# A hybrid attention and mixture-of-experts layer: heads of the two shortest prompt tiles share an attention step

**Profile.** How to read it: one execution, slowest core, us unless ns; L and a number is a source line. 1 busy time by engine, 2 the same in 40 slices (tenths; PEclk the granted TensorE clock), 3 DMA queues, 4 the chain that set the end, 5 groups by cost and what they waited for, 6 DMA issues and landing times.

```text
span 1058.8 us, 13761 instructions
## 1 busy us (share of the span) xinstructions
PE 978.1 (92%) x4688; PEld 536.9 (51%) x4688; DVE 583.6 (55%) x1178; ACT 260.0 (25%) x583; POOL 274.7 (26%) x402
## 2 busy tenths in 40 slices
PE   3789999999987989999999999879999999999994
PEld 0344555555455655666777677455333344444331
DVE  1455555555566556557676666673644444444542
ACT  1232222222242222223232332103111111111210
POOL 4122222222240111011011000302444425444253
PEclk9789999999999889999999999879999999999997
DMA  9794443443153322112121101697889999999891
GB/s 314 284 407 171 152 152 143 152 152 118 54 183 73 115 88 78 72 70 96 35 90 40 51 20 41 282 387 257 339 335 356 365 413 370 367 363 350 333 336 53
DMA packets 69373, 213.35 MB, mean 202 GB/s; under 512 B 24747, under 2 KB 28478, under 8 KB 53942
## 3 DMA queue, kind: packets, MB, share of 16 engines
q1 hardware_dynamic: 46336, 181.82, 45.9%
q0 software_dynamic: 19440, 26.79, 7.4%
q10 hardware_dynamic: 3526, 3.85, 1.1%
HBM read 190.22 MB, written 65.97 MB: 242 GB/s over the span
## 4 chain that ended last, share of the span: by engine, by line
PE 62%; DMA 17%; DVE 9%; issue 5%; POOL 5%; ACT 1%; ACTq 1%; SPq 0%; DVEq 0%; POOLq 0%
PE bank L1173 14%; PE bank L1345 11%; DMA residual_scratch<-acc,ids 9%; PE bank L1126 8%; PE bank L1552 6%; PE bank L1287 6%; PE bank L1315 5%; PE bank L1578 3%; DMA xg<-ffn_input_scratch,ids 3%; PE bank L1254 2%; DMA out<-acc,ids 2%; PE bank L1138 2%; PE bank L1154 2%; DMA grope<-in_g_knorm 1%; PE bank L1184 1%
## 5 line engine op out<-in xcount | busy, mean ns | idle before, releaser
L1552 PE MATMUL bank<-WGU,xT 128*32 128x512 f32 (+2 forms) x832 | 190.5, 594 | 1.5 <-DVE xT L2596 1.1
L1173 PE MATMUL bank<-W_in,hT 128*128 128x512 f32 (+3 forms) x480 | 172.9, 543 | 3.3 <-DMA W_in<-in_w_in 3.3
L940 POOL TENSOR_SCALAR st<-st 128x1 f32<-128x1 f32 (+5 forms) x76 | 17.6, 231 | 504.2 <-DVEq L1930 219.0
L1173 PEld LDWEIGHTS bank<-W_in,hT 128*128 128x128 f32 (+1 forms) x480 | 80.1, 185 | 91.3 <-issue 84.5
L1552 PEld LDWEIGHTS bank<-WGU,xT 128*32 128x32 f32 (+2 forms) x832 | 69.7, 139 | 103.0 <-issue 103.0
L1345 PE MATMUL bank<-W_out,mT 128*128 128x512 f32 (+1 forms) x288 | 115.4, 564 | 0.1
L1578 PE MATMUL bank<-WD,hidT 128*32 128x512 f32 (+2 forms) x416 | 99.5, 604 | 2.7 <-DVE hidT L2612 2.7
L1315 PEld LDWEIGHTS bank<-vall,probT 128*128 128x128 f32 x616 | 76.9, 192 | 15.7 <-issue 14.6
L1287 PE MATMUL bank<-kT,qT 104*128 104x512 f32 (+5 forms) x224 | 80.3, 497 | 0.7 <-ACTq L1799 0.6
L2372 DVE COPY probT<-bank 128x512 f32<-128x512 f32 (+3 forms) x92 | 50.8, 552 | 54.6 <-PE bank L1126 47.7
L1315 PE MATMUL bank<-vall,probT 128*128 128x64 f32 (+1 forms) x616 | 78.9, 273 | 0.0
(11 more groups left out here) (316 smaller groups left out, 1309.7 us busy)
## 6 DMA issues: line engine op xcount, KB each, us to landing
WGU<-in_w_gate_e SPq DMA_DIRECT2D x32, 1024.0 KB, 9.2
WGU<-in_w_up_e SPq DMA_DIRECT2D x32, 1024.0 KB, 12.7
WD<-in_w_down_e SPq DMA_DIRECT2D x32, 1024.0 KB, 7.9
ada_w<-in_w_ada SPq DMA_DIRECT2D x24, 1024.0 KB, 7.7
kbuf<-k_scratch SPq DMA_DIRECT2D x12, 384.0 KB, 5.1
xbuf<-in_x_prompt SPq DMA_DIRECT2D x8, 512.0 KB, 3.7
W_in<-in_w_in SPq DMA_DIRECT2D x2, 2048.0 KB, 19.3
W_out<-in_w_out SPq DMA_DIRECT2D x1, 4096.0 KB, 20.6
```

Source lines behind the costliest of these rows:

```text
L1173: ins = mm(out, hT[:, place_of[t] % 2, k, :R], W_in[:, k, c0 + c.start:c0 + c.stop], start=(k == 0), stop=(k == KD - 1))
L1552: ins = mm(out[c:c + n], xT[:, k, c:c + n], WGU[LOADS.index(x) % SLOTS][:, :, k, :], start=(k == 0), stop=(k == KD - 1))
```

**Old kernel.**

| what | value |
|---|---|
| time, median of 3 runs | 1064.7 us (1061.47 to 1065.66) |
| profiled execution | 1060.52 us, span 1058.8 us |
| TensorE busy | 978.1 us, 92% of the span |
| VectorE busy | 583.6 us, 55% |
| ScalarE busy | 260.0 us, 25% |
| GpSimd busy | 274.7 us, 26% |
| scores of all tiles (L1287) | 224 matmul instructions, 80.3 us |
| probabilities times values (L1315) | 616 matmul instructions, 78.9 us |

**Reference program.**

```python
def chunk_causal_attend(q, q_pos, k, v, k_pos):
    s = jnp.einsum("bqhd,bkhd->bhqk", q.astype(jnp.float32), k.astype(jnp.float32)) * (QK_DIM ** -0.5)
    mask = (k_pos[None, :] // CHUNK) <= (q_pos[:, None] // CHUNK)
    s = jnp.where(mask[None, None], s, -jnp.inf)
    p = jax.nn.softmax(s, axis=-1)
    return jnp.einsum("bhqk,bkhd->bqhd", p, v.astype(jnp.float32)).astype(v.dtype)
...
    merged = jnp.concatenate([rms_norm(att, lw["g_out_attn"]), rms_norm(gm, lw["g_out_gmlp"])], axis=-1)
    return merged @ lw["w_out"], ckv_new, krope_new, v_rows
...
    x = x + gt_a * mix
    h = rms_norm(x, lw["g_norm_ffn"]) * (1 + sc_m) + sh_m
    x = x + gt_m * hier_moe(h, lw)
```

**Modification.** Steps of prompt tile 0 (s = 1) now take four heads and those of tile 1 (s = 2) two, with the scores of the heads side by side in one bank of 512 columns. One reduction gives the row maxima of all heads of a step, one more operation negates them; ScalarE still makes one exponential for each head; the transposes of a step fill one bank, and one copy moves them. The work beside the steps is gathered by the list SHARES. The preparation of tile 1 moves from the sixth step of s = 1 to the last step of s = 0, ScalarE's part of it from the seventh step of s = 1 to the first. GpSimd writes the query masks of s = 1 and s = 2 ahead of the key mask, and each later one ahead of a reciprocal root. The negated maxima alternate between two places.

```diff
@@ -544,9 +544,23 @@
 
         return ps[half * DEC:(half + 1) * DEC] if t == SAMPLE else ps[:]
 
+    def per_step(t):
+
+        return {SAMPLE: 2, 0: 4, 1: 2}.get(t, 1)
+
+    def side_by_side(t):
+
+        return t != SAMPLE and per_step(t) > 1
+
     def head_steps(s):
 
-        return H // 2 if seq[s] == SAMPLE else H
+        return H // per_step(seq[s])
+
+    SHARES = {(1, 0): (0, 1, 2), (1, 1): (3, 4, 5, 6, 7), (2, 0): (0,), (2, 1): (1, 2), (2, 2): (3, 4), (2, 3): (5, 6, 7)}
+
+    def shares(s, h):
+
+        return SHARES.get((s, h), (h,))
 
     STEPS = [(s, h) for s in range(len(seq)) for h in range(head_steps(s))]
     step_at = {sh: u for u, sh in enumerate(STEPS)}
@@ -554,7 +568,8 @@
 
     def heads_of(t, h):
 
-        return [(2 * h + j, j * DEC) for j in range(2)] if t == SAMPLE else [(h, 0)]
+        n = per_step(t)
+        return [(2 * h + j, j * DEC) for j in range(2)] if t == SAMPLE else [(n * h + j, j * nkeys(t)) for j in range(n)]
 
     def slot0(t):
 
@@ -568,36 +583,40 @@
         return PAST + DEC if t == SAMPLE else P * (t + 1)
 
     def blocks(t):
-        n = nkeys(t)
+        n = nkeys(t) * (per_step(t) if side_by_side(t) else 1)
         return [(b, min(P, n - P * b)) for b in range((n + P - 1) // P)]
 
     OUT_PARTS = [(0, 0, 3), (0, 3, 6), (0, 6, KD), (1, 0, 2), (1, 2, 4), (1, 4, 6), (1, 6, KD)]
-    sums = lambda s: 16 if s % 2 == 0 else 64
+    sums = lambda s: 52 if s == 2 else 16 if s % 2 == 0 else 64
+    minus_max = lambda s: 0 if s % 2 == 0 else 32
 
     VECTORS = {(0, 1): (0, 0), (0, 2): (0, 1), (0, 3): (0, 2), (1, 0): (1, 0), (1, 1): (1, 1), (1, 5): (1, 2)}
 
     RANK_STEP = 6
+    PREPARED = {(0, 1): 1, (0, 3): 2} | {(s, head_steps(s) - 3): s + 1 for s in range(2, LAST)}
+    PREPARED_ACT = {(0, 2): 1, (1, 0): 2} | {(s, head_steps(s) - 2): s + 1 for s in range(2, LAST)}
 
     def beside(s, h):
 
 
         work = []
-        if (s, h) in VECTORS:
-            work += [("vectors", *VECTORS[s, h])]
-        if s == 1 and h == 2:
-            work += [("fold", 0, 0)]
-        if s >= 2 and h < 3:
-            work += [("W_out", s - 2, 4 + h)]
-        if s and h == 3:
-            work += [("mT", s - 1, 0)]
-        if s and h >= 4:
-            work += [("W_out", s - 1, h - 4)]
-        if s >= 2 and h == 6:
-            work += [("h2T", s - 2, 0)]
-        if s >= 2 and h == 7:
-            work += [("router", s - 2, 0)]
-        if s < LAST and h == head_steps(s) - 3:
-            work += [("prep", s + 1, 0)]
+        for i in shares(s, h):
+            if (s, i) in VECTORS:
+                work += [("vectors", *VECTORS[s, i])]
+            if s == 1 and i == 2:
+                work += [("fold", 0, 0)]
+            if s >= 2 and i < 3:
+                work += [("W_out", s - 2, 4 + i)]
+            if s and i == 3:
+                work += [("mT", s - 1, 0)]
+            if s and i >= 4:
+                work += [("W_out", s - 1, i - 4)]
+            if s >= 2 and i == 6:
+                work += [("h2T", s - 2, 0)]
+            if s >= 2 and i == 7:
+                work += [("router", s - 2, 0)]
+        if (s, h) in PREPARED:
+            work += [("prep", PREPARED[s, h], 0)]
         if s == LAST and h == RANK_STEP:
             work += [("rankA", 0, 0)]
         return work
@@ -970,7 +989,7 @@
         def query_mask(s):
 
             t = seq[s]
-            if s >= 2:
+            if s >= 3:
                 g.wait_ge(s_heads, s - 1)
             g.wait_ge(s_rs, n_roots)
             g.tensor_scalar(qT[QK:KM, s % 2], bcast(first_rows[QK:KM].unsqueeze(1), [NT, H, P]),
@@ -1007,6 +1026,8 @@
             g.sem_inc(s_fold, 1)
 
         query_mask(1)
+        query_mask(2)
+        g.wait_ge(s_qmask, 2)
         do(g.memset(kT[QK:KM, 0, :], NEG))
         do(g.affine_select(out=kT[QK:KM, 0, :], in_=kT[QK:KM, 0, :], compare_op=ALU.is_ge, fill=0.0, base=-DEC, pattern=[[1, SEQ]], channel_multiplier=-P))
         do(g.affine_select(out=kT[QK:KM, 0, :], in_=kT[QK:KM, 0, :], compare_op=ALU.is_ge, fill=0.0, base=P - 1, pattern=[[-1, SEQ]], channel_multiplier=P))
@@ -1016,11 +1037,12 @@
             if s:
                 r = ROWS[seq[s - 1]]
                 rstd(st2[:r, 42:43], st2[:r, 42:43])
+            if 2 <= s < LAST:
+                query_mask(s + 1)
+                g.wait_ge(s_qmask, s + 1)
             if s >= 2:
                 r = ROWS[seq[s - 2]]
                 rstd(st2[:r, 41:42], st2[:r, 40:41])
-            if 1 <= s < LAST:
-                query_mask(s + 1)
         expert_order()
         rstd(st2[:, 42:43], st2[:, 42:43])
         early_bases()
@@ -1284,7 +1306,8 @@
                 m = min(512, n - c0)
                 out = psum[bank + c0 // 512]
                 for head, at in heads_of(t, h):
-                    ins = mm(out[at:at + R, 0:m], qT[:depth, s % 2, head, :R], kT[:depth, head, k0 + c0:k0 + c0 + m], start=True, stop=True)
+                    dst = out[:R, at:at + m] if side_by_side(t) else out[at:at + R, 0:m]
+                    ins = mm(dst, qT[:depth, s % 2, head, :R], kT[:depth, head, k0 + c0:k0 + c0 + m], start=True, stop=True)
             ins.then_inc(s_S[u % 2], 1)
 
         def PT(s, h):
@@ -1311,7 +1334,13 @@
             if h == 0 and s:
                 pe.wait_ge(s_Ofree, s)
             wide = len(heads_of(t, h)) * VD
-            for b, r in bl:
+            if side_by_side(t):
+                n = nkeys(t) // P
+                for i, (head, _) in enumerate(heads_of(t, h)):
+                    for b in range(n):
+                        ins = mm(psum[7][:, head * VD:(head + 1) * VD], probT[:, u % 2, i * n + b], vall[:, b, head * VD:(head + 1) * VD],
+                                 start=(b == 0), stop=(b == n - 1))
+            for b, r in [] if side_by_side(t) else bl:
                 ins = mm(psum[7][:, h * wide:(h + 1) * wide], probT[:r, u % 2, b], vall[:r, slot0(t) + b, h * wide:(h + 1) * wide],
                          start=(b == 0), stop=(b == len(bl) - 1))
             if h == head_steps(s) - 1:
@@ -1486,7 +1515,7 @@
         S(0, 1)
         for s, h in STEPS:
             PT(s, h)
-            turning = s and h == 3
+            turning = s and 3 in shares(s, h)
             if turning:
                 O(s, h - 1)
                 mT_(s - 1)
@@ -1793,7 +1822,8 @@
                 turn(("kT1", kt), 1, kslot(t, kt) * P, r)
                 act.sem_inc(s_keys, 1)
             if s >= 2:
-                act.wait_ge(s_heads, s - 1)
+                u = step_at[s - 2, head_steps(s - 2) - 1]
+                act.wait_ge(s_S[u % 2], u // 2 + 1)
             turn(("qT0", t), 0, None, ROWS[t], s % 2)
             turn(("qT1", t), 1, None, ROWS[t], s % 2)
             act.sem_inc(s_qkT, 1)
@@ -1805,11 +1835,16 @@
             if u >= 2:
                 act.wait_ge(s_PT, u - 1)
             bank = scores(u)
-            if n > 512:
-                do(A(prob[:R, u % 2, 0:512], psum[bank][:R, :], ACT.Exp, bias=st2[:R, h:h + 1], accum_out=st2[:R, c:c + 1]))
-                do(A(prob[:R, u % 2, 512:n], psum[bank + 1][:R, 0:n - 512], ACT.Exp, bias=st2[:R, h:h + 1], accum_out=st2[:R, c + 8:c + 9]), sig[id(s_prob)])
+            at = minus_max(s)
+            if side_by_side(t):
+                for i, (head, c0) in enumerate(heads_of(t, h)):
+                    do(A(prob[:R, u % 2, c0:c0 + n], psum[bank][:R, c0:c0 + n], ACT.Exp, bias=st2[:R, at + head:at + head + 1],
+                         accum_out=st2[:R, sums(s) + head:sums(s) + head + 1]), *([sig[id(s_prob)]] if i == len(heads_of(t, h)) - 1 else []))
+            elif n > 512:
+                do(A(prob[:R, u % 2, 0:512], psum[bank][:R, :], ACT.Exp, bias=st2[:R, at + h:at + h + 1], accum_out=st2[:R, c:c + 1]))
+                do(A(prob[:R, u % 2, 512:n], psum[bank + 1][:R, 0:n - 512], ACT.Exp, bias=st2[:R, at + h:at + h + 1], accum_out=st2[:R, c + 8:c + 9]), sig[id(s_prob)])
             else:
-                do(A(prob[:R, u % 2, 0:n], psum[bank][:R, 0:n], ACT.Exp, bias=st2[:R, h:h + 1], accum_out=st2[:R, c:c + 1]), sig[id(s_prob)])
+                do(A(prob[:R, u % 2, 0:n], psum[bank][:R, 0:n], ACT.Exp, bias=st2[:R, at + h:at + h + 1], accum_out=st2[:R, c:c + 1]), sig[id(s_prob)])
 
         def probabilities_turned(s, h):
             tag = ("PT", seq[s], h, 1)
@@ -1822,10 +1857,10 @@
             exps(s, h)
             if on_act(s, 1):
                 probabilities_turned(s, h)
-            if s >= 2 and h == 3:
+            if s >= 2 and 3 in shares(s, h):
                 x2_squares(act, s - 2, do, sig)
-            if s < LAST and h == head_steps(s) - 2:
-                prep(s + 1)
+            if (s, h) in PREPARED_ACT:
+                prep(PREPARED_ACT[s, h])
         def router_exponentials(n, a, b):
 
             act.wait_ge(s_rx, n)
@@ -2346,13 +2381,18 @@
             u = step_at[s, h]
             R, n, bank = P, nkeys(t), scores(u)
             dve.wait_ge(s_S[u % 2], u // 2 + 1)
-            if n > 512:
+            at = minus_max(s)
```

(17 more changed lines are left out.)

**Predicted.** The prediction took TensorE to bound the kernel where the change acts. Its terms summed as 2.9 + 10 + 2 - 5 = +10 us, giving 1074 us, range 1066 to 1082 us, with slower by over 0.5% at 0.77.

**Effect.** Slower: a run takes 1.7% more time than it did.

The changed kernel took 1083.8 us (median of five runs) against 1064.7 us before: 19.1 us more, ratio 1.017 (95% interval 1.0144 to 1.0197). The prediction of 1074 us had the direction and about half of the size, and the time lies above its range of 1066 to 1082 us. One of those five runs, the profiled one, took 2028.7 us, with TensorE busy for 1968.9 us on instructions that took it 988.7 us in another execution; the ratio leaves it out, and every trace of the change shown here is of another execution of the same kernel, of 1082.26 us.

What follows compares the result with a forecast made beforehand.

Steps and rivals of the forecast that it cites:

- TensorE idles some 10 us for the keys of s = 2: Behind the transposes of the sample's last step, TensorE would idle from 337 to 347-349 us for these keys, some 10 us.
- The second mask costs 2.9 us: GpSimd's second query mask, written ahead of the key mask, makes the next key tile come later: about +2.9 us.
- The sample's merge adds 2 us of waits: The short tile has only two steps to hide the sample's merge in: about 2 us of new waits.
- 5 us of the old gaps come back: TensorE's 2.44 us idle ahead of the second half of the merged tile's transposes, with smaller gaps, is regained: estimated 5 us.
- The clock taken as even, a term put at nothing: TensorE's granted clock, 0.79 between 334 and 358 us, was taken as even in the sum, adding no time.

**Why the prediction was right in its direction and too small in its size.**

The main cause of the 19.1 us: with four heads in a step, tile 0 has only two steps, so the keys of the tile behind it (s = 2) are transposed at the end of the sample, about 5 us before SyncE even issues their load. TensorE stood still for 10.58 us there, and the matmuls behind the wait ran at a lower granted clock. Loading these keys and queries early in the changed kernel, with nothing else edited, took it from 1082.3 to 1068.8 us; moving only this preparation in the kernel before, with one head in every prompt step, took that from 1064.2 to 1077.7 us with a gap of 10.95 us. The same early loads in the kernel before changed its time by a ratio of 0.9975 (0.9949 to 1.0001). The prediction had this wait and its size; it failed where it left the clock out of the sum, and it missed a second gap of 4.39 us.

- *TensorE idles some 10 us for the keys of s = 2.* Right, 10.58 us. The forecast put TensorE's arrival at 337 us and took the issue of the load from the kernel before, at 342.45; they came at 340.86 and 346.17. Both were about 4 us later, which cancels. That need not be luck: with the second mask moved behind the key mask both came over 6 us earlier, at 334.44 and 339.74, and the gap was 10.58 us again. The load took 5.3 us from issue to use where the forecast reckoned with up to 7.
- *The second mask costs 2.9 us.* The mechanism is right: from the start of GpSimd's first query mask the key mask's copy was issued after 9.42 us, against 6.60 us before, +2.8 us, and TensorE reached the next keys 17.86 us after the sample's query transposes, against 14.98, +2.9 us. But in the kernel before with only the preparation moved, which has no second mask there, that way took 17.04 us too, at a granted clock of 0.56 in place of 0.89. And putting the mask back behind the key mask gave 1081.4 against 1082.3 us, with overlapping intervals, so as a term of the whole time it is not shown.
- *The sample's merge adds 2 us of waits.* About right as a size: the new waits there are 1.40, 1.11 and 0.42 us. The largest is not the merge's: it ended with VectorE's copy of `bc_next`, rows of the conditioning vectors, whose work the two steps also gather.
- *5 us of the old gaps come back.* More did. In the stretch from the key transposes of s = 1 to those of s = 5, 10.58 + 4.39 + 1.40 + 1.11 + 0.42 us of new gaps are 17.9, and the idle time grew by 10.1, so about 8 us came back, among them the 1.99, 0.80 and 2.44 us of the kernel before. But the sum left out a new gap of 4.39 us. In the four steps of tile 1 (two heads each) ScalarE's squares of the sample's residual and its part of the next preparation fall into one step, the squares first; they wait for VectorE, and the preparation behind them. With the two turned round the gap is 0.40 us, and on top of the early loads the kernel went from 1068.8 to 1059.6 us. This is one of the two terms that were missed, and the prediction names no such wait.
- *The clock taken as even, a term put at nothing.* This step failed. From the preparation of s = 2 to that of s = 3 the same 196 or so matrix instructions kept TensorE busy for 34.77 us at a granted clock of 0.75 behind the gap, and for 29.68 us at 0.90 with the loads early and no such gap. A gap of ten cost about five more in the work after it, at the lower of TensorE's two clocks (1.2 and 2.4 GHz) for part of it. The gap of 4.39 us had its own price: the 372 or so matrix instructions behind it took 78.87 us at 0.94, and 74.53 us at 1.00 where ScalarE's turned order had closed it. The kernel before paid some of the same for its old gaps, so the net in the stretch is +5.2 us. The Trainium skill's page "TensorE: Matmul & The Clock Gate", in its section on HAM oscillation, tells of the same pattern: a wait for a DMA lets the clock drop, and the next matmuls run at the lower rate. The trace agrees: 0.75 behind the wait for the load, 0.90 without that wait.

In that stretch the account is: 15.3 us longer, of it 10.1 of idle time and 5.2 of slower matmuls. With its terms as measured the predicted sum reads 2.9 (the way to the keys of s = 1, mask and clock together) + 10.6 + 2.9 (waits of the wide steps) + 4.4 + 5.2 (clock) - 7.8 (old idle time gone) = +18.2 us, in place of 2.9 + 10 + 2 - 5 = +10.

Neither large gap is inherent in the sharing: one came from the order of the loads, the other from ScalarE's order in a step that sharing had filled. With both closed the kernel is at a ratio of 0.9951 (0.9924 to 0.9978) to the kernel before. How much of that is the sharing is open, since the early loads alone are at 0.9975 (0.9949 to 1.0001) and the intervals overlap.

**What to carry to other kernels.**

When a stage is cut into fewer steps, everything that was timed by step number moves with it. List for each moved job which load it needs and when that load is issued, on the queue's own program order, before counting what the fewer steps save; and list which jobs that were steps apart now share one, in whose order on which engine. Price an idle gap of TensorE above its own length, from stretches of the same work behind a gap and without one.

**What the runs showed of the hardware.**

- The clock nearly doubled the reward of closing a gap: turning round ScalarE's order alone, on top of the early loads, took out 3.9 us of idle time in the stretch, and 3.5 us of busy time with it (121.26 to 117.78 us for the same instructions, granted clock 0.92 to 0.95).
- A delayed load can be hidden by a slower TensorE. The 16 instructions of the sample's first scores took 2.17 us in three traces and 3.86 to 4.11 us in four others, one of them of the kernel before with only a later preparation moved, so the second mask is not needed for it. With the mask ahead and most of the work behind these scores fast (granted clock 0.87 on the way from the sample's query transposes), TensorE waited 5.08 us for the next keys; with it slow (0.54) it waited 0.43 us. The way to these keys was 17.64 and 17.86 us, nearly the same. The idle time alone would have told opposite stories.
